# Loads of the down projection moved to another queue, one tile pair kept on chip, and the last norm split in halves of the tokens, in a one-core encoder layer

**Profiler page.** How to read it: one execution, slowest core, us unless ns; L and a number is a source line. 1 busy time by engine, 2 the same in 40 slices (tenths; PEclk the granted TensorE clock), 3 DMA queues, 4 the chain that set the end, 5 groups by cost and what they waited for, 6 DMA issues and landing times.

```text
span 2192.6 us, 24423 instructions
## 1 busy us (share of the span) xinstructions
PE 2065.0 (94%) x9194; PEld 1687.2 (77%) x9194; DVE 1416.4 (65%) x1627; ACT 635.7 (29%) x973; POOL 1174.3 (54%) x752
## 2 busy tenths in 40 slices
PE   6899999999899999999998999898899999989995
PEld 5487788887688877778887888786788888867884
DVE  7767597655765979553334365456777767676686
ACT  4333223232344410001112123234223222234442
POOL 2078688877455532213333331036599999955550
PEclk9899999999999999999999999999999999999997
DMA  6333343445877462332113142211223232378772
GB/s 222 125 124 111 111 147 133 156 139 177 291 260 248 144 176 64 92 94 61 49 50 122 49 154 67 97 39 58 68 92 110 92 125 91 126 245 276 241 242 89
DMA packets 142547, 293.70 MB, mean 134 GB/s; under 512 B 12512, under 2 KB 37728, under 8 KB 141792
## 3 DMA queue, kind: packets, MB, share of 16 engines
q1 hardware_dynamic: 104368, 240.16, 32.3%
q10 hardware_dynamic: 38064, 51.99, 7.2%
HBM read 226.06 MB, written 67.09 MB: 134 GB/s over the span
## 4 chain that ended last, share of the span: by engine, by line
PE 69%; DVE 18%; DMA 5%; issue 3%; POOL 2%; ACT 2%; SPq 1%; ACTq 0%; DVEq 0%
PE ps L467 68%; DMA raw<-in_dn 2%; DVE f_g L1525 2%; DVE w_lo L2057 1%; DMA d_act<-f_g 1%; POOL w_lo L985 1%; DVE h L2066 1%; DVE tables L1525 1%; DVE acc L1525 1%; DVE ua_lo L1525 1%; DMA h<-in_x 1%; DVE sq L1917 1%; POOL raw L1052 1%; DVE xt_lo L2047 1%; DVE ua_lo L1534 1%
## 5 line engine op out<-in xcount | busy, mean ns | idle before, releaser
L985 POOL TENSOR_TENSOR w_lo<-raw,w_hi 128x512 fp32r<-128x512 f32 x352 | 538.1, 1545 | 266.1 <-ACT w_hi L1136 266.1
L467 PE MATMUL ps<-xt_hi,w_hi 128*128 128x512 f32 x1320 | 522.1, 396 | 33.4 <-DVE xt_lo L2047 16.2
L467 PE MATMUL ps<-xt_lo,w_hi 128*128 128x512 f32 x1320 | 518.8, 393 | 0.0
L467 PE MATMUL ps<-xt_hi,w_lo 128*128 128x512 f32 x1320 | 518.4, 393 | 0.0
L1136 ACT ACTIVATE w_hi<-raw 128x512 fp32r<-128x512 f32 x462 | 278.7, 625 | 484.5 <-POOL raw L1004 259.9
L993 POOL TENSOR_SCALAR w_hi<-raw 128x1024 fp32r<-128x1024 f32 x54 | 61.8, 1145 | 502.7 <-PE ps L467 502.7
L467 PEld LDWEIGHTS ps<-xt_hi,w_hi 128*128 128x128 f32 x1320 | 251.2, 190 | 94.0 <-issue 35.4
L1004 POOL TENSOR_TENSOR raw<-raw 128x512 f32<-128x512 f32 x178 | 273.6, 1547 | 49.0 <-DMA raw<-in_gu 41.8
L467 PEld LDWEIGHTS ps<-xt_hi,w_lo 128*128 128x128 f32 x1320 | 250.9, 190 | 53.1
L467 PEld LDWEIGHTS ps<-xt_lo,w_hi 128*128 128x128 f32 x1320 | 251.0, 190 | 51.7 <-issue 0.2
L467 PE MATMUL ps<-ua_hi,w_hi 128*128 128x512 f32 x608 | 240.0, 395 | 9.2 <-DVE ua_lo L1525 5.6
(11 more groups left out here) (286 smaller groups left out, 2851.8 us busy)
## 6 DMA issues: line engine op xcount, KB each, us to landing
raw<-in_dn SPq DMA_DIRECT2D x264, 256.0 KB, 3.9
raw<-in_gu SPq DMA_DIRECT2D x88, 512.0 KB, 5.8
raw<-in_weights SPq DMA_DIRECT2D x54, 512.0 KB, 3.5
d_act<-acc SPq DMA_DIRECT2D x22, 512.0 KB, 2.8
d_act<-sq SPq DMA_DIRECT2D x22, 512.0 KB, 3.8
d_act<-f_g SPq DMA_DIRECT2D x22, 512.0 KB, 4.7
raw<-in_kv SPq DMA_DIRECT2D x16, 512.0 KB, 3.5
xt_hi<-d_act SPq DMA_DIRECT2D x8, 1024.0 KB, 7.4
```

The lines of the kernel that those rows point to most:

```text
L467: ins = nc.tensor.matmul(out, lhsT, rhs, start=start, stop=stop)
L985: add(lo, src, hi.bitcast(F32), op=ALU.subtract).then_inc(s_w_low["pool"], 1)
```

**Timings so far.**

| what | before |
|---|---|
| median of 3 runs | 2197.57 us (2196.0 to 2202.48) |
| the profiled execution | 2194.49 us, span 2192.6 us |
| TensorE busy | 2065.0 us (94%) |
| VectorE / GpSimd / ScalarE busy | 1416.4 / 1174.3 / 635.7 us |
| granted clock of TensorE, mean | 0.976 |
| chain of waits, shares | PE 69%, DVE 18%, DMA 5%, issue 3% |
| HBM read and written | 226.06 and 67.09 MB, 134 GB/s mean |

**Computes.**

```python
h = h + 0.5 * _swiglu(_rms_norm(h, ffn1_norm), ffn1_w_gate, ffn1_w_up, ffn1_w_down)   # D_FF = 2816
...
h = h + merged @ w_mix_out            # pooling and a state-space mixer, gated
h = h + _cross_attention(_rms_norm(h, xattn_norm), _rms_norm(mem, mem_norm), w_q, w_kv, w_xo)
h = h + 0.5 * _swiglu(_rms_norm(h, ffn2_norm), ffn2_w_gate, ffn2_w_up, ffn2_w_down)
return _rms_norm(h, final_norm)

def _rms_norm(v, g):
    r = lax.rsqrt(jnp.mean(v * v, axis=-1, keepdims=True) + EPS)
    return v * r * g

def _swiglu(u, w_gate, w_up, w_down):
    return (silu(u @ w_gate) * (u @ w_up)) @ w_down
```

**Patch.** ACT_CHUNKS loses its last chunk, and the tile pair of pass 10 of each segment is no longer stored and read: six of its combinations stay in acc, sq and f_g, the seventh goes to a part of prep. The first six reads of activations are issued on ScalarE's queue (first_acts) between steps of the last gate and up tile and after pass 1. VectorE makes the five sums of the last pair one at a time in down's passes 4 to 8 (act_sum), no longer all before pass 4. For f = 1, segment 5's banks are emptied at d = 69 and 70, the sum, factor and spread of half C1 are done during segment 6 (last_sums before pass 71, last_spread before pass 74), and VectorE scales C1 of tiles 0 to 3 before it empties the last banks, and of tiles 4 to 7 behind that. C0 follows. SyncE stores the output in sixteen parts of 128x512, formerly eight of 128x1024 on ScalarE's queue.

```diff
-ACT_CHUNKS = ((0, 4), (4, 8), (8, 10), (10, 11))
+ACT_CHUNKS = ((0, 4), (4, 8), (8, 10))
...
+LAST_SUMS, LAST_SPREAD, LAST_FACTOR, LAST_ROOT = 71, 74, 75, 71
+LAST_ODD, LAST_ODD_ADDS = (58, 59, 60, 62), (63, 64, 66)
+LAST_EVEN, LAST_EVEN_ADDS = (67, 68), (71, 72)
...
+            if kp == FP - 1:
+                if s == len(DN) - 1:
+                    return prep[:, 2 * KP * HALF:3 * KP * HALF].rearrange("p (k x) -> p k x", k=KP), 2
+                t, c = ((acc[:], 0), (f_g[:, 0], 0), (acc[:], 1), (f_g[:, 0], 1), (sq[:], 0), (sq[:], 1))[s]
+                return t.rearrange("p (c x) -> p c x", c=2), c
...
+        def last_squares(q, c):
+
+            a, b = slice(0, HALF), slice(HALF, L)
+            return (f_g[:, 0, a], f_g[:, 0, b], rn[:, b], (rn[:, a], sq[:, b])[1 - c])[q]
...
+                        if f == 1 and d == LAST_SUMS:
+                            last_sums(1)
+                        if f == 1 and d == LAST_SPREAD:
+                            last_spread(1)
...
+            def last_sums(c):
+
+                pe.wait_ge(s_dev, dn_evacs(1, 5))
+                pe.wait_ge(s_total, 4 - c)
+                for t in range(HALF // P):
+                    ins = nc.tensor.matmul(last_bank(c, 0)[:, t:t + 1], acc[:, c * HALF + t * P:c * HALF + (t + 1) * P],
+                                           ones[:, 0:1], start=True, stop=True)
+                ins.then_inc(s_norm, 1)
+
+            def last_spread(c):
+                pe.wait_ge(s_fac, 4 - c)
+                nc.tensor.matmul(last_bank(c, 1), ones_r[:], diag_hi[:, 0:HALF], start=True, stop=False)
+                nc.tensor.matmul(last_bank(c, 1), ones_r[:], diag_lo[:, 0:HALF], start=False, stop=True).then_inc(s_fsp, 1)
...
-            wait_banks(1, 6)
-            sum_squares(L)
-            spread(L)
+            last_sums(0)
+            last_spread(0)
...
-                if d == 4:
-                    sp.wait_ge(s_actst, 64 * (FP * f + FP - 1))
-                    sp.wait_ge(s_gstep, last + 1)
-                    act_load(f, 0, 0)
-                if d == 5:
-                    act_load(f, 0, 1)
-                if d == 6:
-                    sp.wait_ge(s_gstep, last + 2)
-                    act_load(f, 0, 2)
-                if d == 7:
-                    act_load(f, 1, 0)
-                if d == 10:
-                    sp.wait_ge(s_gstep, last + 7)
-                    act_load(f, 1, 1)
-                if d == 11:
-                    act_load(f, 1, 2)
-                if d == 13:
-                    act_store(f, FP - 1)
-                if d == 14:
-                    sp.wait_ge(s_actst, 64 * FP * (f + 1))
-                    act_load(f, 0, 3)
-                    act_load(f, 1, 3)
                 for s, first, emptied in ((2, 16, None), (3, 24, None), (4, 34, 0), (5, 46, 2), (6, 57, 3)):
                     if d == first and emptied is not None:
...
+            for c in (1, 0):
+                for m in range(KT):
+                    sp.wait_ge(s_final, KT * (1 - c) + m + 1)
+                    at = slice(c * HALF, (c + 1) * HALF)
+                    sp.dma_start(a["out"][m, :, at], h[:, m, at]).then_inc(s_out, 16)
+            sp.wait_ge(s_out, 16 * 2 * KT)
...
-                                act.wait_ge(s_actst, 64 * (FP * f + n // 2))
+                                act.wait_ge(s_actst, 64 * ((FP - 1) * f + n // 2))
...
+                        if n == FT - 1:
+                            first_acts(f, i)
...
+                    if d == 1:
+                        first_acts(f, 7)
+                    if f == 0:
+                        finish_odd(d, f, next_hi, gi + 1)
+                    else:
+                        finish_half(d)
...
+                        act.wait_ge(s_bgo, KT + 2 * MP + q + 1)
+                        last_square(q, 0)
+                    root(HALF // P)
...
+            def first_acts(f, i):
+
+                last = GU_N * f + 7 * (FT - 1)
+                for at, s, c in ((1, 0, 0), (1, 0, 1), (2, 0, 2), (2, 1, 0), (7, 1, 1), (7, 1, 2)):
+                    if at == i:
+                        act.wait_ge(s_gstep, last + i)
+                        k0, k1 = ACT_CHUNKS[c]
+                        t, k = act_home(s, k0)
+                        load(t[:, k:k + k1 - k0], d_act[s, k0:k1].rearrange("k p x -> p k x"), acts_arrived(f, s, k0)[0])
+
+            def last_square(q, c):
+                at = slice(c * HALF, (c + 1) * HALF)
+                nc.scalar.activation(last_squares(q, c), h[:, 2 * q, at], ACT.Square).then_inc(s_bsq, 1)
+
+            def finish_half(d):
+
+
+                if d in LAST_ODD:
+                    q = LAST_ODD.index(d)
+                    act.wait_ge(s_bgo, KT + q + 1)
+                    if q == 0:
+                        act.wait_ge(s_a_lo, DN_N + FP * 4)
+                    if q == 3:
+                        act.wait_ge(s_badd, KT - 2 + 1)
+                    nc.scalar.activation((acc[:], rn[:], f_g[:, 0], rn[:])[q], h[:, 2 * q + 1], ACT.Square).then_inc(s_bsq, 1)
+                if d in LAST_EVEN:
+                    for q in (0, 1) if d == LAST_EVEN[0] else (2, 3):
+                        act.wait_ge(s_bgo, KT + MP + q + 1)
+                        if q == 0:
+                            act.wait_ge(s_badd, KT - 2 + 3)
+                        last_square(q, 1)
+                if d == LAST_ROOT:
+                    root(HALF // P)
 
             def act_high(f, d):
 
...
                 if first + 2 * MP <= d < first + 4 * MP and (d - first) % 2 == 0:
...
-                def act_sums():
-
-                    (b11, b12), (b21, b22) = ((x[:, C0], x[:, C1]) for x in (acc, sq))
-                    tt(f_g[:, 0, C0], b11, b12, ALU.add)
-                    tt(f_g[:, 0, C1], b11, b22, ALU.add)
-                    tt(f_g[:, 1, C0], b21, b22, ALU.add)
-                    tt(b12, b12, b22, ALU.subtract)
-                    v.tensor_tensor(b21, b21, b11, ALU.subtract).then_inc(s_act, 1)
...
-                    if n % 2:
-                        act_sums()
+                    if n % 2 and not last:
+                        for k in range(5):
+                            act_sum(k)
                     behind(n)
...
+                    if d < 9:
+                        act_sum(d - 4, last=True)
                     s, k = d // FP, d % FP
-                    if s and 3 <= k < 3 + MP:
...
+                if f == 1:
+                    for m in range(MP):
+                        scale_last(m, 1)
...
+                    for m in range(MP, KT):
+                        scale_last(m, 1)
+                    for q in range(MP):
+                        add_last(q, 0)
+                    factor_diag(last_bank(0, 0), HALF, s_fac)
+                    for m in range(KT):
+                        scale_last(m, 0)
+
+            def add_last(q, c):
+
+                at = slice(c * HALF, (c + 1) * HALF)
+                dve.wait_ge(s_bsq, KT + MP * (2 - c) + q + 1)
+                tt(acc[:, at], acc[:, at], last_squares(q, c), ALU.add, tally=totals if q == MP - 1 else last_adds)
+
+            def scale_last(m, c):
+
+                at = slice(c * HALF, (c + 1) * HALF)
+                if m == 0:
+                    dve.wait_ge(s_fsp, 4 - c)
+                v.scalar_tensor_tensor(out=h[:, m, at], in0=h[:, m, at], scalar=gains[:, 5, m:m + 1], in1=last_bank(c, 1),
+                                       op0=ALU.mult, op1=ALU.mult).then_inc(s_final, 1)
+
+            def finish_half(d):
+
+
+                if d in LAST_ODD_ADDS:
+                    q = LAST_ODD_ADDS.index(d) + 1
+                    dve.wait_ge(s_bsq, KT + q + 1)
+                    tt(acc[:], acc[:], (rn[:], f_g[:, 0], rn[:])[q - 1], ALU.add, tally=last_adds)
+                if d in (69, 70):
+                    for mp in (0, 1) if d == 69 else (2, 3):
+                        evacuate(1, 5, mp)
+                        dve.wait_ge(s_dev, dn_evacs(1, 4) + (mp + 1) * len(DN[5][2]))
+                        first(finals)
+                if d in LAST_EVEN_ADDS:
+                    for q in (0, 1) if d == LAST_EVEN_ADDS[0] else (2, 3):
+                        add_last(q, 1)
+                if d == LAST_FACTOR:
+                    factor_diag(last_bank(1, 0), HALF, s_fac)
+
+            def act_sum(k, last=False):
+
+                x, y = acc, sq
+                C0, C1 = slice(0, HALF), slice(HALF, L)
+                if k == 0:
+                    tt(f_g[:, 0, C0], x[:, C0], x[:, C1], ALU.add)
+                if k == 1:
+                    tt(f_g[:, 0, C1], x[:, C0], y[:, C1], ALU.add)
+                if k == 2:
+                    tt(acts_at(len(DN) - 1, FP - 1) if last else f_g[:, 1, C0], y[:, C0], y[:, C1], ALU.add)
+                if k == 3:
+                    tt(x[:, C1], x[:, C1], y[:, C1], ALU.subtract)
+                if k == 4:
+                    v.tensor_tensor(y[:, C0], y[:, C0], x[:, C0], ALU.subtract).then_inc(s_act, 1)
 
...
```

(105 more changed lines are left out.)

**After the run.** About level: a run takes 0.48% less time than it did.

| what | before | after |
|---|---|---|
| median | 2201.44 us (2196.0 to 2202.48, 6 runs) | 2190.39 us (2184.74 to 2193.95, 6 runs) |
| ratio to before | | 0.9952, 95% interval 0.9932 to 0.9971 |
| profiled execution, span | 2194.49, 2192.6 us | 2192.71, 2190.8 us |
| traffic of the DMA engines | 293.70 MB | 286.37 MB |

The ratio is 10.6 us of 2201.4, with an interval of 6.4 to 15 us. So the stages of the two traces are compared instead. Their bounds are starts of matmuls, found by counting the twelve matmuls of each pass back from a down's last one.

A forecast was written before the change was run, and what follows sets the result against it. The prediction took TensorE to bound nearly the whole kernel. It summed 16 us at the two downs' starts and 5 us at the last norm to 21 us, taken from 2197.6: 2177 us, range 2168 to 2189.

The forecast's parts named there:

- the norm's part: Second down's end and tail: 10.7 us moved ahead, 2.6 back, about 3 paid by TensorE, leaving 5 us saved.
- TensorE pays about 3 us for the inserted sum and spread: Second down's last segment: cost to TensorE of the half C1 sum and spread placed among the passes, about 3 us.
- The prediction's counter-case: ScalarE's in-order waits and overfull VectorE hold TensorE up some us per pass: about 2205 us; slower by over 0.3%: 0.04.
- That is 8 us, and the second down starts the same way: 16 us: Starts of both downs: 5 us of gap, 1.5 of lower clock, 1.5 of loads, store and read, in each.
- The 6.5 us gap before pass 4: First down's start: TensorE idle about 6.5 us while VectorE makes five sums; 5 us of it counted as saved.
- 1.5 us per down: Start of each down: loads issued earlier and the dropped store and read may give 1.5 us more.
- The tail: Behind the last product: half of sum matmuls, scaling and 1.22 us operations move ahead, 10.7 us, of which 2.6 return.

**Why the prediction was wrong.**

The prediction was 2177 us (2168 to 2189), 21 us less than the 2197.6 us of the kernel before: 16 us at the starts of the two down products and 5 us at the last norm. The kernel took 2190.4 us beside 2201.4 us for the kernel before, 10.6 us less by the ratio.

**The main cause of the result.** The start of the two down products became about 8.5 us shorter, half of what was counted; the norm's part was worth nothing in the traces. It took 9.0 us from the tail (31.0 to 22.0 us) and gave back 9.6 us in down's last segment (18.8 to 28.4 us from pass 70 to the last matmul), because TensorE met the sum of half C1 before VectorE had its input ready. With the start's part alone and the old norm the kernel took 2189.8 us, and with the new norm and only the first reads back on SyncE's queue 2188.5 us, both beside 2196.9 us for the kernel before.

**The step that failed at the norm** was "TensorE pays about 3 us for the inserted sum and spread". It measured 9.6 us: 5.15 us of waiting, 1.84 us of sum, 2.0 us because the granted clock was low after the wait, 0.5 us of spread. The prediction priced the inserted instructions and not whether their input would be there. With the sum three passes later, and its factor and spread one and two passes later, the long wait was gone, the sum took 0.95 us, and pass 70 to the end took 46.4 us instead of 50.4.

**Why VectorE was late.** It was busy with pauses of 0.3 us at most from 2098 to 2150 us, as the change had put the adds of the odd squares, segment 5's evacuations (in two passes, formerly four) and the C1 adds in this stretch. Most groups of its operations with two inputs in SBUF took 0.75 to 1.26 us in the mean, since GpSimd was working: an operation that started under one of GpSimd's ended 0.55 us behind that one's end, fourteen times of fourteen. With GpSimd's weight sums cut to 8 columns in the last two segments they took 0.69 us, and TensorE's wait fell from 5.15 to 0.9 us. The Trainium skill, SBUF — State Buffer, section SBUF: two separate sides, states that of a VectorE operation with two SBUF inputs and a GpSimd operation that reads SBUF the one that starts first holds the ports that the two share for its whole length, and the other fully blocks. The traces agree: a VectorE add of 128x8 that started under GpSimd took 1.25 us and ended with it. The prediction's counter-case, with a chance of a few per cent, had VectorE "overfull in passes 4 to 8 and 67 to 76", which was the right place, but it forecast about 2205 us from it, slower than before.

**The step that failed at down's starts** was "That is 8 us, and the second down starts the same way: 16 us"; by size this term missed by more (16 against 8.5) than the norm's. The 6.5 us gap before pass 4 did go, and passes 0 to 4 together became 6.0 us shorter in the first down and 8.5 in the second (means of five traces with this start against one before). What the sum left out is what came behind. In passes 5 to 9 TensorE lost 1.9 and 2.8 us (0.1 each before): there VectorE made the sums one by one, at up to 1.78 us each under GpSimd, and the second down's passes 6 and 7 took 4.1 us each (2.72 is the rule). In passes 15 to 18 it lost 2.9 and 2.7 us (0.9 and 3.2 before), as the low parts came late behind VectorE's wait for weights; in one trace GpSimd waited 5.5 us there for a load. In all, the first down's first 22 passes went from 71.9 to 69.8 us, 2.1 us, and the second's first 19 from 66.4 to 59.9, 6.5 us. With all five sums made at once again passes 0 to 4 were nearly as slow as before (10.1 to 11.6 us over the rule, against 11.1 to 11.3), nothing was lost in passes 5 to 9 and 15 to 18, and the kernel took 2192.3 us (ratio 0.9974 to before). The spreading itself is thus worth about 3.5 us of stage time, and the rest is put down to the pair kept on chip, which was not run alone. Why passes 15 to 18 lost nothing in that kernel is not shown.

**The reads on ScalarE's queue** were one of the grounds for 1.5 us per down. With these reads back on SyncE's queue the kernel took 2188.5 us (ratio 0.9954, against 0.9952), no slower. In the second down they seem to cost: TensorE waited 4.4 to 5.4 us before pass 0 in six traces with them, 3.4 us before the change and 2.8 us with the reads back on SyncE's. In the first down this wait fell from 2.2 to about 1 us with either queue. Counted with it, the two starts gain about 3.3 and 5.2 us, the same sum.

**The tail** was nearly right: 10.7 us less 2.6, or 8.1 us, were forecast, 9.0 us measured.

**What stays open.** The interval of the total (6.4 to 15 us) is wide beside 8.5 us of stages, and the stages before are those of one trace. The code between the downs, almost the same in all kernels, took from 1173.7 to 1184.3 us in eight traces, so single spans say little here. What the profile shows of the wait before pass 0 of the second down has no releaser, so its cause is open too.

**What to carry to other kernels.**

Work that is pulled from the tail into a full pipeline costs its instructions plus the time by which its input is late there, plus the lower clock after the wait; look up when the producing engine will be done, and place the consumer behind that. A gap that is taken away at one place can come back in part behind it: count how the passes after it fare, not the gap alone. An engine with 65% busy over the span can be full just in the stretch where the work is to go: read the busy time in windows of 5 or 10 us of that stretch. Where VectorE and GpSimd share the work, price VectorE's two-input operations by their length in that stretch (0.68 to 1.78 us here for 128x512), not by the shortest.

**What the runs showed of the hardware.**

- VectorE operations with two inputs in SBUF that started under a running GpSimd sum ended behind it: 128x512 ones 0.55 us behind, fourteen times of fourteen, 128x8 adds 0.02 to 0.03 us behind after 1.25 us, three times of three. Operations that read one of their inputs from PSUM kept 0.68 us beside GpSimd.
- It went the other way too: GpSimd's sums of 128x512 took 1.29 us alone and, from 2095 to 2150 us of the kernel with the change, up to 1.77 us, once 2.34, when they started under such a VectorE operation.
- The eight sum matmuls of 128x1 took 1.84 us after a 5.15 us wait and 0.95 us without one. The matmuls behind the wait took 0.63 to 0.77 us and the granted clock was 0.79 in those 10 us, the mean of a stretch at 1.2 GHz and one at 2.4; without the wait it was 1.00.
